# Routing by products from tiles on chip, a later wait for gate rows, and a deferred weight load in a two-layer trunk

### What does this kernel compute?

```python
for i in range(DEPTH):                         # 2
    sh1, sc1, g1, sh2, sc2, g2 = ada_params(c, w_ada[i], b_ada[i])   # silu(c) @ w_ada + b_ada
    h = rmsnorm(x, norm1[i]) * (1.0 + sc1) + sh1
    o = retention_mixer(h, ...) if i == 0 else mla_attend(*mla_project(h, ...))
    x = x + g1 * o
    x = x + g2 * grouped_moe(rmsnorm(x, norm2[i]) * (1.0 + sc2) + sh2, ...)
...
def grouped_moe(h, w_router, router_bias, w_gate, w_up, w_down):
    s = jax.nn.sigmoid((x @ w_router).astype(F32))
    ...                                        # best group of 4 experts, then the top 2 in it: eid, w
    gate = jnp.sum(jax.nn.one_hot(eid, N_EXPERTS, dtype=F32) * w[..., None], axis=1)
    a = jnp.einsum('nd,edf->nef', x, w_gate)
    u = jnp.einsum('nd,edf->nef', x, w_up)
    act = jax.nn.silu(a) * u * gate[..., None].astype(x.dtype)
    return jnp.einsum('nef,efd->nd', act, w_down).reshape(B, T, D)
```

### What was edited?

1. Expert 0 is no longer gathered from DRAM. A 0/1 matrix per tile (`pick_first`, rank equals column and chosen equals expert 0) multiplies the normalised rows of the five tiles, which lie on chip, so that 40 products of 128x128 give the transposed rows of expert 0 directly. All five tiles now keep a place of their own (`h2_tile`); the last one lies in a gather buffer. The 26 idle products and the 8 transposes ahead of the first expert go.
2. The gate/up product of expert 0 waits for the second half of its rows only at its fifth step.
3. The wait of VectorE for the gate rows of layer 0 moves from ahead of the head loop to the output sums.
4. The chunks of the modulation lose their three idle products each, and ScalarE handles the normalised tiles at other points of that order.
5. The weights of expert 2 (and of 3 in layer 0, which are issued behind it) wait until the gather of expert 1 has landed.

```diff
--- before.py
+++ after.py
...
-        M = carve([("rows", 6144), ("rt", 1200), ("h2", 2048), ("xg", 2048), ("xgT", 2048),
-                   ("act", 512), ("actT", 512), ("ysb", 2048), ("gate2", 1024), ("last", 1024)])
+        M = carve([("rows", 6144), ("rt", 1200), ("h2", 2048), ("ysb", 2048), ("xgT", 2048),
+                   ("act", 512), ("actT", 512), ("xg", 2048), ("gate2", 1024), ("last", 1024)])
         rows = M["rows"].rearrange("p (g c d) -> p g c d", g=3, c=2)
...
         sums_T = M["xgT"][:, 10 * P:11 * P]
+        pick_first = M["xgT"][:, 11 * P:16 * P].rearrange("p (t n) -> p t n", n=P)
         w_mod = M["rt"][:, 640:912]
...
         xg = M["xg"].rearrange("p (b d) -> p b d", b=2)
+        h2_tile = [h2b[:, 0, :], h2b[:, 1, :], h2b[:, 2, :], h2b[:, 3, :], xg[:, 0, :]]
         xgT = M["xgT"].rearrange("p (b k n) -> p b k n", b=2, k=KT)
...
         xn = [R["y"][:, 0:2048].rearrange("p (b d) -> p b d", b=2), A["xn"].rearrange("p (b d) -> p b d", b=2)]
-        junk = {0: R["v"][:, 0:D], 1: wr[:, 12288:12288 + D], 2: A["cqT"][:, 0:D], 3: wr[:, 16896:16896 + D], 4: M["h2"][:, D:2 * D]}
+        junk = {0: R["v"][:, 0:D], 1: wr[:, 12288:12288 + D], 2: M["xgT"][:, 0:D], 3: wr[:, 16896:16896 + D], 4: M["h2"][:, D:2 * D]}
         lat_junk = A["P"][:, 0:768]
...
                     sp.wait_ge(S("h2_ready"), l * NT + t + 1)
-                    sp.dma_start(h2d[l][t * P:(t + 1) * P, :], h2b[:, t % 4, :])\
+                    sp.dma_start(h2d[l][t * P:(t + 1) * P, :], h2_tile[t])\
                         .then_inc(S("h2_out" if t else "h2_first"), 16)
...
                     sp.dma_start(fin_row, a["norm_final"].partition_broadcast(P)).then_inc(S("misc_in"), 16)
+                sp.wait_ge(S("gath1"), l * 128 + 16)
                 w_load(2, 2)
...
                                          in_=ysb[:, b, :], in_offset=None, compute_op=ALU.add).then_inc(S(f"y_out{b}"), 16)
-                gather(0)
                 gather(1)
...
                 pre_bank_free(j)
-                idle_products(j % 4, 3)
                 pe.wait_ge(S(f"ring_full{s}"), full[s].next())
...
                     cols = slice(hf * 512, hf * 512 + 512)
-                    mmul(bank[hf], ident[:], h2b[:, 0, cols], start=True, stop=False)
+                    mmul(bank[hf], ident[:], h2_tile[PT][:, cols], start=True, stop=False)
                     mm = mmul(bank[hf], ident[:], rows[:, 1, 1, cols], start=False, stop=True)
                 mm.then_inc(S("h2_sum"), 1)
                 idle_products(IDLE_BANK[l], 6)
-                pe.wait_ge(S("sel"), l + 1)
+                pe.wait_ge(S("sel"), 2 * l + 1)
                 msk = rt[3]
...
+                def first_rows(k):
+                    for t in range(NT):
+                        mm = mmul(banks(0, 2)[:, tile_cols(k)], h2_tile[t][:, tile_cols(k)], pick_first[:, t, :],
+                                  start=(t == 0), stop=(t == NT - 1))
+                    return mm
                 idle_products(IDLE_BANK[l], 8)
+                pe.wait_ge(S("sel"), 2 * l + 2)
+                pe.wait_ge(S("h2_ready"), (l + 1) * NT)
+                for k in range(4):
+                    mm = first_rows(k)
+                mm.then_inc(S("sel_mm"), 1)
+
                 pe.wait_ge(S("onehot"), l + 1)
                 for q in range(2 * NT):
                     g = q % 4
                     mm = mmul(bank[6][32 * g:32 * g + 32, P:2 * P], sent[:, q].rearrange("p o e -> p (o e)"), onehot[:, q, :],
                               start=(q < 4), stop=(q + 4 >= 2 * NT), tile_position=(0, 32 * g))
                 mm.then_inc(S("rt_sum"), 1)
+                first_rows(4)
+                first_rows(5)
                 pe.wait_ge(S("rt_copied"), (l + 1) * (NT + 1))
-                mmul(bank[6][:, 0:32], sums_T, pick32[:], start=True, stop=True).then_inc(S("ids_mm"), 1)
+                mmul(bank[6][:, 0:32], sums_T, pick32[:], start=True, stop=True).then_inc(S("sel_mm"), 1)
                 def gathered_T(e):
-                    pe.wait_ge(S(f"gath{e.par}"), l * 128 + e.half * 16 + 16)
+                    pe.wait_ge(S(f"gath{e.par}"), l * (128 if e.par else 112) + e.half * 16 + (16 if e.par else 0))
                     pe.wait_ge(S("xa"), l * NE + e.n)
...
                     pe.wait_ge(S(f"w_full{e.buf}"), l * 192 + e.quarter * 48 + 48)
+                    first = isinstance(e.n, int) and e.n == 0
                     pe.wait_ge(S("xa"), l * NE + e.n + 1)
-                    pe.wait_ge(S("xd"), l * NE + e.n + 1)
+                    if not first:
+                        pe.wait_ge(S("xd"), l * NE + e.n + 1)
                     pe.wait_ge(S("act"), l * NE + e.n)
                     for k in range(KT):
+                        if first and k == 4:
+                            pe.wait_ge(S("xd"), l * NE + 1)
                         mm = mmul(bank[2][:], xgT[:, e.par, k, :], expert_w(e.buf)[0][:, k].rearrange("p g f -> p (g f)"),
...
-                idle_products(IDLE_BANK[l], 26)
-                gathered_T(fixed(0, 4))
+                first_rows(6)
+                first_rows(7).then_inc(S("tr_done"), 1)
                 pe_step(pe, gate_up, gathered_T, down, act_T)
...
                     chunk_evac(c, j)
-                for i in {3: (0, 1), 5: (2,), 7: (3, 4)}.get(j, ()):
+                for i in {3: (0,), 5: (1,), 7: (2, 3, 4)}.get(j, ()):
                     norm_evac(0, 0, i)
...
                 act.wait_ge(S("h2_sum"), l + 1)
-                A_(h2b[:, 0, 0:512], bank[0], ACT.Copy)
-                A_(h2b[:, 0, 512:1024], bank[1], ACT.Copy).then_inc(S("h2_ready"), 1)
+                A_(h2_tile[PT][:, 0:512], bank[0], ACT.Copy)
+                A_(h2_tile[PT][:, 512:1024], bank[1], ACT.Copy).then_inc(S("h2_ready"), 1)
                 if l == 0:
                     rows_evac(1)
                 act.wait_ge(S("rt_sum"), (l + 1) * (NT + 1))
                 A_(sums_T, bank[6][:, P:2 * P], ACT.Copy).then_inc(S("rt_copied"), 1)
                 def x_evac(e):
-                    act.wait_ge(S("tr_done"), l * NE + e.n + 1)
+                    if isinstance(e.n, int) and e.n == 0:
+                        act.wait_ge(S("sel_mm"), 2 * l + 1)
+                    else:
+                        act.wait_ge(S("tr_done"), l * NE + e.n + 1)
                     if not (isinstance(e.n, int) and e.n < 2):
...
                 dve.wait_ge(S("rstd"), n * NT + t + 1)
-                hb = h2b[:, t % 4, :]
+                hb = h2_tile[t]
                 v.scalar_tensor_tensor(out=hb, in0=x[:, t, :], scalar=rs[:, t:t + 1], in1=rows[:, 0, c, :],
...
             def op_evac(h):
+                dve.wait_ge(S("g1_in0"), 32)
                 for t in range(NT):
...
             head(0)
-            dve.wait_ge(S("g1_in0"), 32)
             with dve.Fori(1, RH) as h:
...
                 dve.wait_ge(S("rstd"), (2 * l + 2) * NT)
-                dve.wait_ge(S("h2_first"), 16 * l + 16)
-                v.scalar_tensor_tensor(out=h2b[:, 0, :], in0=x[:, PT, :], scalar=rs[:, PT:PT + 1], in1=rows[:, 0, 1, :],
+                v.scalar_tensor_tensor(out=h2_tile[PT], in0=x[:, PT, :], scalar=rs[:, PT:PT + 1], in1=rows[:, 0, 1, :],
                                        op0=ALU.mult, op1=ALU.mult).then_inc(S("used"), 1)
...
                 L(v.reciprocal(wts[:, 2, :], wts[:, 2, :]))
+                rank, slot, blk = rq[8][:, 0:10], rq[9][:, 0:10], rq[10][:, 0:10]
+                dve.wait_ge(S("rank_done"), l + 1)
+                rank_0 = rq[11][:, 0:NT]
+                L(v.tensor_copy(rank_0, bank[5][:, 0:NT * NE].rearrange("p (t e) -> p t e", t=NT)[:, :, 0]))
+                for t in range(NT):
+                    ins = v.tensor_scalar(pick_first[:, t, :], row_no[:], rank_0[:, t:t + 1], chosen[:, t, 0:1], ALU.is_equal, ALU.mult)
+                ins.then_inc(S("sel"), 1)
                 for j, oh in enumerate((oh1, oh2)):
                     L(v.tensor_tensor(wts[:, j, :], wts[:, j, :], wts[:, 2, :], ALU.mult))
                     L(v.tensor_tensor(sent[:, NT * j:NT * j + NT, 0, :], bce(tok_f[:]), oh, ALU.mult))
                     L(v.tensor_tensor(sent[:, NT * j:NT * j + NT, 1, :], bce(wts[:, j, :]), oh, ALU.mult))
-                rank, slot, blk = rq[8][:, 0:10], rq[9][:, 0:10], rq[10][:, 0:10]
-                dve.wait_ge(S("rank_done"), l + 1)
                 for j, oh in enumerate((oh1, oh2)):
...
                 v.tensor_copy(cnt[:], cntf[:]).then_inc(S("cnt_ready"), 1)
-                dve.wait_ge(S("ids_mm"), l + 1)
+                dve.wait_ge(S("sel_mm"), 2 * l + 2)
                 v.tensor_scalar(ids[:], bank[6][:, 0:16], -1.0, 0.0, ALU.add, ALU.max).then_inc(S("ids_ready"), 1)
...
                 x_evac(fixed(0, 4))
+                dve.wait_ge(S("h2_first"), 16 * l + 16)
+                dve.wait_ge(S("h2_out"), (16 * NT - 16) * (l + 1))
                 for u in range(3):
                     one(fixed(u, 4))
-                dve.wait_ge(S("h2_first"), 16 * l + 16)
```

(1 more changed line is left out.)

### What did one profiled run look like?

The page is one execution under the profiler, slowest core; times in us unless marked ns, Lnnn a source line. Parts: engine busy times, 40 slices in busy tenths (PEclk is TensorE's granted clock), DMA queues, the critical chain, the costliest instruction groups (busy, mean ns, idle before and its releaser), DMA issues.

```text
span 1795.1 us, 17321 instructions
## 1 busy us (share of the span) xinstructions
PE 1692.6 (94%) x6352; PEld 954.5 (53%) x6352; DVE 702.7 (39%) x1183; ACT 260.8 (15%) x554; POOL 185.5 (10%) x282
## 2 busy tenths in 40 slices
PE   5999989999999999999999999899999989899995
PEld 3864375644755466744464444354666654544442
DVE  1435533356333652345662332322233333523324
ACT  5100000000000000000121111322332311111111
POOL 2000100011000110001011221110000000112211
PEclk9999999999999999999999999999999999999998
DMA  8632542015510272103866999820000041669994
GB/s 296 221 141 94 198 173 93 2 47 186 200 47 0 93 259 80 47 0 136 256 240 213 343 341 331 273 94 3 21 24 10 1 140 71 238 208 344 340 320 141
DMA packets 159362, 281.26 MB, mean 157 GB/s; under 512 B 11428, under 2 KB 106424, under 8 KB 154184
## 3 DMA queue, kind: packets, MB, share of 16 engines
q1 hardware_dynamic: 144616, 236.39, 37.6%
q0 software_dynamic: 9248, 33.61, 7.0%
q10 hardware_dynamic: 5440, 10.49, 1.7%
HBM read 247.09 MB, written 33.37 MB: 156 GB/s over the span
## 4 chain that ended last, share of the span: by engine, by line
PE 81%; DMA 6%; SPq 5%; DVE 4%; issue 2%; ACT 2%; ACTq 0%; POOL 0%; POOLq 0%; DVEq 0%
PE banks L1160 11%; PE banks L1084 11%; PE banks L1333 8%; PE banks L1059 8%; PE banks L1464 4%; PE banks L1563 4%; PE banks L1350 3%; PE banks L1156 3%; PE banks L1228 3%; DMA wr<-in_moe_w_down 3%; SPq L657 3%; PE banks L1238 2%; PE banks L1216 2%; PE banks L1419 2%; PE banks L1495 2%
## 5 line engine op out<-in xcount | busy, mean ns | idle before, releaser
L1333 PE MATMUL banks<-wr,arena 128*128 128x512 f32 x512 | 230.8, 604 | 10.2 <-DMA wr<-in_moe_w_down 7.2
L1160 PE MATMUL banks<-wr 128*128 128x512 f32 x432 | 191.4, 593 | 0.0
L1084 PE MATMUL banks<-wr 128*128 128x256 f32 x768 | 169.5, 379 | 0.0
L1333 PEld LDWEIGHTS banks<-wr,arena 128*128 128x128 f32 x512 | 96.5, 194 | 123.2 <-issue 121.8
L1084 PEld LDWEIGHTS banks<-wr 128*128 128x128 f32 x768 | 145.3, 190 | 22.7 <-issue 3.7
L1059 PE MATMUL banks<-wr,arena 128*128 128x512 f32 x320 | 142.6, 600 | 1.3 <-ACT arena L1670 1.3
L1160 PEld LDWEIGHTS banks<-wr 128*128 128x128 f32 x432 | 80.0, 190 | 91.2 <-issue 91.2
L1350 PE MATMUL banks<-wr,arena 128*128 128x512 f32 x256 | 115.4, 593 | 0.9 <-ACT arena L1783 0.9
L1059 PEld LDWEIGHTS banks<-wr,arena 128*128 128x128 f32 x320 | 60.2, 193 | 72.1 <-issue 71.7
L876 POOL DMA_INDIRECT acc_dram<-arena,put_ids x30 | 60.2, 2005 | 265.5 <-DVE arena L2338 257.2
L2323 DVE SCALAR_TENSOR_TENSOR arena<-banks,slot_w,arena 128x256 f32<-128x256 f32 x32 | 15.5, 484 | 182.0 <-ACT arena L1779 182.0
(11 more groups left out here) (320 smaller groups left out, 2197.0 us busy)
## 6 DMA issues: line engine op xcount, KB each, us to landing
wr<-in_w_ada SPq DMA_DIRECT2D x24, 2048.0 KB, 7.6
wr<-in_moe_w_gate SPq DMA_DIRECT2D x32, 1024.0 KB, 13.8
wr<-in_moe_w_up SPq DMA_DIRECT2D x32, 1024.0 KB, 16.3
wr<-in_moe_w_down SPq DMA_DIRECT2D x32, 1024.0 KB, 16.2
wr<-in_ret_w_in SPq DMA_DIRECT2D x12, 2048.0 KB, 14.5
wr<-in_ret_w_in SPq DMA_DIRECT2D x8, 1024.0 KB, 11.2
wr<-in_ret_w_out SPq DMA_DIRECT2D x4, 2048.0 KB, 7.7
arena<-mod_rows_dram SPq DMA_DIRECT2D x14, 512.0 KB, 6.8
```

The lines of the kernel that those rows point to most:

```text
L1084: mm = mmul(dst[:, r * 256:r * 256 + 256], lhs, rhs, start=(start and r == 0 and k == 0), stop=(k == 3), skip_group_check=True)
L1160: mm = mmul(dst, X[X_OF[p]][:, k, cols], W[p][:, k, :], start=(k == 0 and p not in ("P2", "P7", "P3")), stop=(k == 3), skip_group_check=True)
L1333: mm = mmul(bank[2][:], xgT[:, e.par, k, :], expert_w(e.buf)[0][:, k].rearrange("p g f -> p (g f)"), start=(k == 0), stop=(k == KT - 1))
```

### What were the times without the change?

| what | value |
|---|---|
| time, median of 3 (range) | 1793.38 us (1790.06 to 1795.24) |
| profiled execution: time / span | 1796.69 us / 1795.1 us |
| PE busy | 1692.6 us, 94% of the span |
| DMA moved | 281.26 MB, mean 157 GB/s |
| second head, first product to first output product (L1084 at 229.95, L1059 at 271.37) | 41.42 us |
| third head, the same (447.94, 480.57) | 32.63 us |
| one 128x128 product, two instructions, in L1103 (7.14 us x64) | 0.22 us |
| layer 0: token ids ready on DVE (L2289) | 934.73 us |
| layer 0: weights of experts 2 and 3 issued | 927.78 to 943.7 us |
| layer 0: weights of expert 4 issued | 970.08 us |
| layer 0: last expert's weights landed | 1122.8 us |
| layer 1: gather of expert 0 issued; its first gate/up product, duration | 1562.58; 1573.53, 9.98 us |
| layer 1: weights of experts 2 and 4 issued | 1557.92; 1597.05 us |

### Faster or slower?

The edit saved 1.2% of the run time.

The changed kernel takes 1770.27 us (median of 4, 1768.92 to 1773.81) against 1792.58 us before: ratio 0.9882, 95% interval 0.9865 to 0.9900. The medians lie 22.3 us apart; by the ratio it is about 21 us less, and further down, too, "us less" behind a ratio is worked out from the ratio. The forecast was 1772 us in a range of 1764 to 1781. The profiled execution took 1773.81 us with a span of 1772.2 us (1795.1 before).

The account below looks back on a forecast made before the run. TensorE was taken to set the time almost everywhere, with the weight stream catching up later in the mixtures. Terms 8.8 + 4.5 + 7 + 1 = 21.3 us off 1793.4 gave 1772 us, range 1764 to 1781.

Parts of the forecast that it names:

- The second head: Second head: without VectorE's early wait for the gate rows, 32.63 us instead of 41.42 us, about 8.8 us less.
- Layer 0's first expert: Layer 0 routing: forty products start gate/up 6 to 8 us earlier; with experts 2 and 3 loading later, some 4.5 remain.
- Layer 1: Layer 1 routing: only one expert deferred, transfers keep a gap before expert 4, so 7 us gained in full.
- The modulation chunks: Modulation chunks: taking out idle products gives 0 to 3 us unless TensorE's clock drops; 1 us taken.
- The way to slower: Layers and first projections: half clock, plus late loads adding 6 us; 29 us cost against 20.3 gained, about 1802; slower 0.02.

### Why was the prediction right, and where its terms were off?

The main cause is the routing part: expert 0's rows come from products with tiles on chip instead of a gather from DRAM. Up to the last expert the trace shows 3.3 us for it in layer 0 and 5.8 us in layer 1, with the cost of the deferred weight loads already taken off. With this part alone the kernel took 1779.5 us against 1792.3 us (11.5 us less by the ratio), and the traces show 5.8 and 6.0 us. Second, VectorE no longer stands still for the gate rows early in the second head: 8.6 us in the trace, and with that wait moved alone the kernel took 1786.0 us against 1792.3 us (6.6 us less by the ratio). Third, some 1.4 us at the modulation chunks, in the mean of nine traces. Against these stands a cost, the deferred weight loads of layer 0, some 2 to 3 us in the traces.

- **The second head (forecast 8.8 us): right.** The forecast took the difference between the second and the third head. The wait for gate rows was a 6.0 us pause plus 2.4 us in which TensorE worked at the lower clock after it (sixteen instructions in 6.06 instead of 3.62 us). Both went.
- **Layer 0's first expert (forecast 6 to 8 us at the expert, 4.5 left at the end): right in kind, the remainder somewhat too large.** Expert 1 starts 6.9 us sooner after the rank product (TensorE's first product for the ranks, where routing goes over to lists of tokens), and 3.3 us are left at the last expert. The forecast had the loads of experts 2 and 3 begin 17.6 us after the rank product; they began 19.7 us after it, in part because the ids came later by 5.5 instead of 4.5 us. What takes it away is the mechanism that was forecast: the weights of experts 2 and 3 now load when expert 4 wants its turn, and the saturated stretch of transfers starts no sooner than these allow. With the loads of layer 0 not deferred the kernel took 1769.6 us against 1774.2 us for the changed kernel beside it.
- **Layer 1 (forecast 7 us in full): over-sized.** The measured share is 5.3 us at expert 1 and 5.8 us at the last one. What failed is the start of the first product: its faster run gave 2.8 us (9.98 to 7.18 us), but it began only 2.6 us sooner, 16.6 instead of 19.3 us after the rank product, where 7 us needed some 4.2 us. The granted clock stood at half in part of that stretch (0.80 on average from 1541 to 1553 us): the sixteen idle instructions ahead of the products took 3.70 us, where they take 1.99 us at the full clock, and the first forty instructions 5.38 us, against 4.63 us in layer 0. The one-hot step was ready at 1546.6 us, before TensorE got to it at 1549.5 us. In the changed kernel with the loads of layer 0 not deferred, which is the same in layer 1, the slow stretch was shorter, and the product began 15.0 us after the rank product: there expert 1 gained 7.0 us and the last expert 7.3 us. So the forecast's 7 us came in one trace, and 5 to 6 us in the other five that route by products.
- **The modulation chunks (forecast 1 us, 0 to 3): right, though the profile misleads.** It shows 2.7 us. Over nine traces the kernels without these idle products end the first projection group 1.4 us sooner on average, and kernels with them differ among each other by 2.6 us, by where the half-clock stretch falls; so even the 1.4 us are weakly shown.
- **The way to slower (half clock where idle products went, so that forty products cost 9 us more in each layer): did not happen in full.** The mean granted clock was 0.988 to 0.991 in the four runs of the changed kernel, and 0.977 to 0.987 in 35 of the kernel before; the forty products took 9.6 us in layer 0 and 10.4 us in layer 1. Part of the first twenty ran at half clock in layer 1, as said above.

Terms of 21.3 us were forecast and 22.9 us went in the profile; the two mixtures gave 9.0 instead of 11.5 us, and the start and the clock elsewhere made up for it. One such piece is 2.0 us between the last expert of layer 0 and the rank product of layer 1, where next to nothing was changed: it took 429.4 us in this trace and 430.6 to 432.2 us in the eight others. The match of the total is partly luck: run again on another chip, the same changed kernel took 1774.2 us against 1791.8 us, 17.4 us less by the ratio. The two parts alone, 11.5 and 6.6 us, add up to 18.1 us, and each of these figures has an interval of 3 to 5 us to either side.

One part of the account was missing from the forecast: the gate/up product of expert 0 waits for the second half of its rows only at its fifth step. That half was copied 3.4 us behind the start of the product in both layers of the changed kernel, so by these rows some 6.9 us of the 12.2 us that the two layers had gained at expert 1 hang on this split wait. This is an estimate; no run has the routing by products without it.

Whether the deferral pays at all: it frees the gather of expert 1 (5.7 us from issue to landing with the weights held back, 9 us beside them) and spares TensorE a pause of about 1 us at expert 1, and in two of the three traces without it a slower product there (8.80 instead of 7.11 us). That is less than the late weights cost in layer 0. In layer 1, where only one expert waits, the stretch from the rank product to the last expert shows no difference (four traces with it, 188.2 to 190.4 us, average 189.7 us; the two without it average 189.5 us). The Trainium skill, "DMA: Bandwidth & Descriptors", section "Queues, rings and completion order", says that a DMA engine takes packets from its queues in turn; the trace agrees: without the deferral in layer 0 the gather was issued at 929.18 us and had landed at 938.3 us, ahead of two weight loads that were issued before it, at 921.94 and 926.65 us, and landed at 939.5 and 942.0 us.

What stays open: how much of the routing part's gain is the clock. With 14 more idle products in the kernel before, both first products ran at full clock and the stretch was 4.2 us shorter in the trace, but the time fell by only 1.3 us with an interval that holds zero. Open is also the size of the deferral's cost. With the loads of layer 0 alone not deferred the time was 4.6 us shorter beside the changed kernel, six runs against six without overlap; with no loads deferred in either layer, on another chip, it had a ratio of 0.9903 to the kernel before, and the changed kernel 0.9882 and 0.9903, so no gain shows there. ScalarE's new order and the split wait were not run alone.

### What carries over to other kernels?

Put a wait where the data is first used, and price it by comparing with a repetition of the same stage that doesn't wait: the pause and the slow instructions behind it go together. Where a product takes many steps, let it start on the half of its input that is there, and look when the other half comes: here it came 3.4 us behind the start. Where a stage is short of compute early and short of transfers later, a load that is put off to help one small transfer is paid for at the end of the stage; ask when the saturated stretch then begins. A pause of TensorE can cost more than its length (6.0 us were followed by 2.4 us lost at the lower clock), so small products that replace a round trip through DRAM may take as long as it and still win: here 9.6 us of products stand against 8.7 us from a gather's issue to its landing, with transposes and copies behind that.

### What did the hardware show unexpectedly?

The same kernel's time follows the mean granted clock of TensorE from one execution to the next. Over 35 executions of the kernel before the time ranged from 1782.7 us at a mean of 0.987 to 1799.3 us at 0.977; the correlation is -0.86, and a fit gives about 1.5 us for each 0.001. In the traces the half-clock stretches fall at different places of identical code: the six idle instructions ahead of the first modulation chunk took 1.49 us in the kernel before and 0.83 us in the one with only the gate-row wait moved, and the first projection began at 47.57 and 45.11 us. The Trainium skill, "TensorE: Matmul & The Clock Gate", Part 1, says that the number of slow products at a start varies from run to run of one kernel; the traces agree. Where the slow stretch falls also decides what it costs. In ten of the twelve routing stretches that were traced with rows by products, TensorE stood 2.0 us ahead of the rank product, waiting for VectorE, and expert 0's gate/up began 15.0 or 16.6 us after the rank product, with idle and row products slowed in between. In the other two the products ahead of the rank product had run slow (1.91 instead of 1.02 us for two instructions of 128x512), TensorE stood only 0.3 us, and the gate/up began 13.5 us after the rank product: the slow stretch had filled a wait. So differences of 2 to 3 us at one place of one trace prove nothing here, and a milestone has to be looked at in several traces.
